# Expert rows through DRAM: indirect dispatch and combine in place of one-hot matmuls, in a two-layer hybrid decoder

**Profiler page.** One profiled execution on the slowest core, in us unless ns is written; L12 is line 12 of the kernel. 1 busy time (PEld: TensorE's weight loads), 2 busy tenths in 40 slices (PEclk: granted clock), 3 DMA queues, 4 the chain that ended last, 5 costly groups with the idle time before them and its releaser, 6 DMA issues.

```text
span 1830.1 us, 25428 instructions
## 1 busy us (share of the span) xinstructions
PE 1803.4 (99%) x9709; PEld 1549.6 (85%) x9709; DVE 1397.3 (76%) x1362; ACT 1068.8 (58%) x926; POOL 21.5 (1%) x37
## 2 busy tenths in 40 slices
PE   8999999999999999989999999999999999999997
PEld 8998888999999988878888888888888888888885
DVE  7677567544457775668989888888898888888987
ACT  5543443534345444436776767677676776776764
POOL 2000000000000000010000000000000000000000
PEclk9999999999999999999999999999999999999999
DMA  6555346455555553457999999999999999999994
GB/s 226 174 161 161 124 153 213 139 184 185 184 154 171 160 161 115 173 198 281 374 345 356 373 332 370 373 327 375 342 356 376 338 360 378 327 371 362 337 378 157
DMA packets 241187, 486.09 MB, mean 266 GB/s; under 512 B 10720, under 2 KB 64096, under 8 KB 241120
## 3 DMA queue, kind: packets, MB, share of 16 engines
q1 hardware_dynamic: 240368, 482.53, 74.2%
q0 software_dynamic: 752, 2.63, 0.4%
HBM read 484.08 MB, written 1.05 MB: 265 GB/s over the span
## 4 chain that ended last, share of the span: by engine, by line
PE 97%; DVE 2%; ACT 1%; issue 0%; DMA 0%; DVEq 0%; ACTq 0%
PE ps L920 29%; PE ps L922 29%; PE ps L921 29%; PE ps L926 6%; PE ps L1290 1%; PE ps L1148 1%; DVE w_lo L1393 0%; PE ps L1099 0%; PE ps L942 0%; PE ps L1127 0%; ACT w_hi L674 0%; PE ps L1040 0%; DMA mem<-in_mem_dram 0%; DVE merged L1701 0%; DVE merged L1704 0%
## 5 line engine op out<-in xcount | busy, mean ns | idle before, releaser
L674 ACT ACTIVATE w_hi<-raw 128x2048 fp32r<-128x2048 f32 x316 | 587.6, 1895 | 99.5 <-PE ps L922 87.7
L1398 DVE TENSOR_TENSOR w_lo<-raw,w_hi 128x2048 fp32r<-128x2048 f32 x192 | 433.7, 2286 | 44.9 <-ACT w_hi L674 44.5
L1393 DVE TENSOR_TENSOR w_lo<-raw,w_hi 128x2048 fp32r<-128x2048 f32 x121 | 277.1, 2292 | 175.2 <-ACT w_hi L674 174.8
L921 PE MATMUL ps<-w_lo,xe_hi 128*128 128x512 f32 x640 | 249.0, 389 | 0.0
L1398 DVE TENSOR_TENSOR w_lo_new<-raw_new,w_hi_new 128x2048 fp32r<-128x2048 f32 x96 | 216.8, 2285 | 21.9 <-ACT w_hi_new L674 21.9
L920 PE MATMUL ps<-xT_hi,w_hi 128*128 128x256 f32 x736 | 211.7, 288 | 0.0
L921 PE MATMUL ps<-xT_lo,w_hi 128*128 128x256 f32 x736 | 208.2, 283 | 0.0
L922 PE MATMUL ps<-xT_hi,w_lo 128*128 128x256 f32 x736 | 208.2, 283 | 0.0
L674 ACT ACTIVATE silu_g<-ps 128x512 f32<-128x512 f32 x67 | 40.0, 598 | 264.9 <-PE ps L922 264.4
L920 PE MATMUL ps<-w_hi,xe_hi 128*128 128x512 f32 x480 | 190.0, 396 | 0.0
L922 PE MATMUL ps<-w_hi,xe_lo 128*128 128x512 f32 x480 | 187.2, 390 | 0.0
(11 more groups left out here) (319 smaller groups left out, 3113.9 us busy)
## 6 DMA issues: line engine op xcount, KB each, us to landing
raw<-in_moe_w_up_dram SPq DMA_DIRECT2D x96, 1024.0 KB, 5.1
raw<-in_moe_w_down_dram SPq DMA_DIRECT2D x80, 1024.0 KB, 5.0
raw<-in_moe_w_gate_dram SPq DMA_DIRECT2D x64, 1024.0 KB, 5.1
raw<-in_w_in_dram SPq DMA_DIRECT2D x62, 1024.0 KB, 5.1
raw_new<-in_moe_w_gate_dram SPq DMA_DIRECT2D x48, 1024.0 KB, 5.1
raw_new<-in_moe_w_down_dram SPq DMA_DIRECT2D x32, 1024.0 KB, 5.0
raw_new<-in_moe_w_up_dram SPq DMA_DIRECT2D x16, 1024.0 KB, 5.2
raw<-in_ffn_w_gate_dram SPq DMA_DIRECT2D x11, 1024.0 KB, 5.2
```

The source lines that it names most:

```text
L674: return eng.activation(dst, src, func, **kw)
L921: eng.matmul(dst, a[0], b[1], start=False, stop=False)
L1393: tt(lo[c % RAW][:, 0:kt * n_], raw[c % RAW][:, 0:kt * n_], hi[c % HI][:, 0:kt * n_].bitcast(f32), ALU.subtract).then_inc(lo_done, 1)
L1398: tt(lo_moe[m % MRAW][:, :], raw_moe[m % MRAW][:, :], hi_moe[m % MHI][:, :].bitcast(f32), ALU.subtract)\
```

**Old kernel.**

- time, median of 3: 1832.16 us (1832.02 to 1837.86)
- profiled execution: its own time, span: 1832.05 us, 1830.1 us
- TensorE busy: 1803.4 us, 99% of the span
- VectorE busy: 1397.3 us, 76%
- ScalarE busy: 1068.8 us, 58%
- GpSimd busy: 21.5 us, 1%
- DMA moved: 486.09 MB, mean 266 GB/s
- chain that ended last: TensorE 97%, VectorE 2%, ScalarE 1%

**Task.**

```python
N_EXPERTS, TOP_K, D_FF_EXPERT = 8, 2, 3584
def _moe_swiglu(u, w_router, wg, wu, wd):
    probs = jax.nn.softmax((ut @ w_router).astype(jnp.float32), axis=-1)
    top_p, top_i = lax.top_k(probs, TOP_K)
    top_p = top_p / jnp.sum(top_p, axis=-1, keepdims=True)
    gates = jnp.sum(jax.nn.one_hot(top_i, N_EXPERTS, dtype=jnp.float32) * top_p[..., None], axis=1).astype(u.dtype)
...
    def block(args):
        xb, gb = args
        h = jax.nn.silu(jnp.einsum('td,edf->tef', xb, wg)) * jnp.einsum('td,edf->tef', xb, wu)
        return jnp.einsum('tef,efd->td', h * gb[..., None], wd)
```

**Change tried.**

- Each token's normed row (x times gain times 1/rms, whole f32) is written by 4 indirect DMAs on GpSimd's queue to a DRAM tensor with 256 rows for each expert, zeroed before. SyncE's queue loads the 128 rows of the next expert, and TensorE transposes them (8 transposes in place of 32 one-hot matmuls).
- The result of each of the first 7 experts is copied from PSUM (not gated) and stored to a second DRAM tensor; 4 indirect DMAs read the two rows of each token back, and VectorE adds them, times their gates, during the last expert. Rows and gates of each choice are worked out on GpSimd.
- `put`, the scatter and a gate on VectorE stay for the last expert; the first expert is still gathered by one-hot matmuls. The last expert stands outside the loop.
- The products of x and gain move from GpSimd to VectorE; the low parts of the rows, the filler matmuls and the splits around the routing are reordered; a memory unit of layer 1 and its transposes move ahead of the dense FFN.

```diff
@@ plan
-            step("unit", c=unit_chunk(mem, c0, form, q), form=form, q=q, to=to, l=l, ex=[], src="mem")
+            if i or not l:
+                mem_unit(l, c0, form, to, q)
...
+            if h and l < L - 1:
+                step("xt", n=3 * (l + 1), src="mem")
...
+        if l < L - 1:
+
+            mem_unit(l + 1, 0, "F", ("km", 0), None)
             step("xt", n=3 * l + 2, src="x")
@@ sync
+                    if more and k == MRAW + 1:
+
+                        eng.wait_ge(m_gath, e * 2 + (r * E * 2 + 2))
+                        eng.wait_ge(dispatched, 16 * 2 * TT)
+                        src = moe_in[S:, :].rearrange("(e s) d -> e s d", s=S)[bass.ds(e, 1), r * P:(r + 1) * P, :]
+                        eng.dma_start(xerow[:, :], src.rearrange("e s d -> (e s) d")).then_inc(xe_loaded, 16)
@@ gpsimd
+            for i in range(E * S // P):
+                eng.dma_start(moe_in[i * P:(i + 1) * P, :], zero).then_inc(zeroed, 16)
+            eng.dma_start(moe_out[(E - 1) * P:E * P, :], zero).then_inc(zeroed, 16)
...
+                    eng.indirect_dma_start(moe_in, bass.IndirectOffsetOnAxis(drow[:, i:i + 1], 0), xg[:, t, :], None)\
+                       .then_inc(dispatched, 16)
...
+            for i in range(2 * TT):
+                eng.indirect_dma_start(ycomb[:, i, :], None, moe_out, bass.IndirectOffsetOnAxis(crow[:, i:i + 1], 0))\
+                   .then_inc(y_back, 16)
@@ scalar
+                    act(yrow[:, :], ps[:, 6:8, :].rearrange("p a b -> p (a b)")).then_inc(y_rows, 1)
+                    eng.wait_ge(y_rows, e + 1)
+                    dst = moe_out.rearrange("(e s) d -> e s d", s=P)[bass.ds(e, 1), :, :]
+                    eng.dma_start(dst.rearrange("e s d -> (e s) d"), yrow[:, :]).then_inc(y_stored, 16)
@@ tensor
-                if a["n"] % 3 == 2:
+                if a["n"] == 3 * L - 1:
                     keep_warm(16)
...
-            keep_warm(8)
+            keep_warm(5)
...
-            def gather(r, e):
-
-                eng.wait_ge(m_pick, e + (r * E + 1))
-                for k in range(KT):
-                    last = mm(ps[:, 2 + k // 4, (k % 4) * P:(k % 4 + 1) * P],
-                              [(v[:, k * P:(k + 1) * P], pick[:, t, :]) for t in range(TT) for v in (xnhi[t], xnlo[:, t, :])])
+            def gather_T(r, e):
+
+
+                eng.wait_ge(xe_loaded, e * 16 + r * E * 16 if r == 0 else e * 16 + (E - 1 + 1) * 16)
+                for k in range(KT):
+                    last = eng.transpose(ps[:, 2 + k // 4, (k % 4) * P:(k % 4 + 1) * P], xerow[:, k * P:(k + 1) * P], ident[:, :])
                 last.then_inc(m_gath, 2)
...
-                if j == 0:
-                    scatter(r, e, 0 if kind == "g" else 1)
...
-                    mm(ps[:, 5, TT * P:TT * P + 2], [(pick[:, t, :], curg[:, t, :]) for t in range(TT)]).then_inc(m_putp, 1)
...
+                elif kind == "u" and j == 1 and alone:
+                    eng.wait_ge(m_pick, own(r, e) + 1)
+                    for t in range(TT):
+                        last = mm(ps[:, 5, t * P:(t + 1) * P], [(pick[:, t, :], identr[:, :])])
+                    last.then_inc(m_putp, 1)
@@ vector
+            def combine(i):
+
+                c, t = i // TT, i % TT
+                eng.wait_ge(y_back, 16 * 2 * TT)
+                stt(x[:, t, :], ycomb[:, i, :], gtok[:, c, t:t + 1], x[:, t, :], ALU.mult, ALU.add).then_inc(m_comb, 1)
+                eng.wait_ge(m_comb, i + 1)
```

More of the change, by code:

```diff
@@ L298, in hybrid_trunk @@
         put = at("put", [P, TT, P], f32r, off=r1 + 17408)
+        xerow = at("xe_rows", [P, D], off=f0 + 28672)
+        yrow = at("y_rows", [P, D], off=r1 + 8192)
+        ycomb = at("y_by_token", [P, 2 * TT, D], off=f0 + 8192)
         gain_f = at("gain_final", [P, D], off=f0 + 24576)
         xnhi = [at(f"x_normed_hi{t}", [P, D], f32r, off=f0 + 16384 + t * D * 4) for t in range(TT)]
-        xnlo = at("x_normed_lo", [P, TT, D], f32r, off=f0 + 8192)
+        xnlo = at("x_normed_lo", [P, TT, D], f32r, off=f0)
         dmask = at("dil_mask", [P, DG, 3 * P])
@@ L369, in hybrid_trunk @@
         cur = at("route_now", [P, TT])
-        curg = at("gate_now", [P, TT, 2], f32r)
-        gs2 = at("slot_gate_parts", [P, 2])
-        gs = at("slot_gate", [P, 1])
+        curg = at("gate_now", [P, TT])
         flag = at("overflow", [P, 1], i32)
+        first_row = at("expert_first_row", [P, TT, E])
+        not_last = at("not_last_expert", [P, TT, E])
+        rowv = at("row_of_token", [P, TT, E])
+        choice = at("choice", [P, 2, TT, E])
+        tree = at("tree", [P, 2, TT, E])
+        out_row = at("row_of_result", [P, TT, E])
+        chosen = at("chosen_rows", [P, 2, TT])
+        drow = at("dispatch_rows", [P, 2 * TT], i32)
+        crow = at("combine_rows", [P, 2 * TT], i32)
+        gtok = at("gates_by_choice", [P, 2, TT])
         assert top[0] <= nc.sbuf_usable_end, (top[0], nc.sbuf_usable_end)
+        moe_in = nc.dram_tensor("moe_rows_in", [E * S, D], f32, kind="Internal").ap()
+        moe_out = nc.dram_tensor("moe_rows_out", [E * P, D], f32, kind="Internal").ap()
         ps = nc.alloc_psum_tensor("ps", [P, 8, HC], f32)
@@ L569, in _, with expert @@
             eng.wait_ge(merged_ready, 4 * L)
-            def experts(r):
[L572 to L585, removed]
+            def expert(r, e, more):
+                for k, (kind, j, part) in enumerate(moe_chunks):
+                    if more and k == MRAW + 1:
[3 more added lines that the diff above has]
+                        eng.dma_start(xerow[:, :], src.rearrange("e s d -> (e s) d")).then_inc(xe_loaded, 16)
+                    eng.wait_ge(chunk_used, e * EC + (NDC + r * E * EC + k - MRAW + 1))
+                    w = {"g": moe_w_gate, "u": moe_w_up, "d": moe_w_down}[kind][0][bass.ds(e, 1)]
+                    if kind == "d":
+                        k0 = 4 * j + 2 * part
+                        src = w[:, k0 * P:(k0 + 2) * P, 0:D]
+                        dst = view(raw_moe[k % MRAW], D, 2)
+                    else:
+                        src = w[:, 4 * part * P:4 * (part + 1) * P, j * HC:(j + 1) * HC]
+                        dst = view(raw_moe[k % MRAW], HC, 4)
+                    eng.dma_start(dst, src.rearrange("e (t p) n -> p (e t) n", p=P))\
+                       .then_inc(moe_loaded[k % MRAW], 16)
@@ L587, in _ @@
+            def experts(r):
+                if r:
+                    eng.dma_start(xerow[:, :], moe_in[P:2 * P, :]).then_inc(xe_loaded, 16)
+                with eng.Fori(0, E - 1) as e:
+                    expert(r, e, True)
+                expert(r, E - 1, False)
             experts(0)
@@ L648, in _ @@
             eng.wait_ge(tr_psum, tr_ht[L - 1][4] + 1)
             eng.dma_start(gain[:, :], norm_ffn[L - 1].partition_broadcast(P)).then_inc(gain_loaded, 16)
[L650 to L659, removed]
             eng.wait_ge(chunk_used, NDC)
             eng.dma_start(gain_f[:, :], norm_final.partition_broadcast(P)).then_inc(gain_f_loaded, 16)
+            n_row = [0]
+            def step(ins):
+                n_row[0] += 1
+                ins.then_inc(row_seq, 1)
+                eng.wait_ge(row_seq, n_row[0])
@@ new lines, in _, with fold @@
+            ptt, pts = eng.tensor_tensor, eng.tensor_scalar
+            def fold(dst, src, op):
+                step(ptt(tree[:, 0, :, 0:4], src[:, :, 0:4], src[:, :, 4:8], op))
+                step(ptt(tree[:, 1, :, 0:2], tree[:, 0, :, 0:2], tree[:, 0, :, 2:4], op))
+                step(ptt(dst.unsqueeze(2), tree[:, 1, :, 0:1], tree[:, 1, :, 1:2], op))
+            eng.wait_ge(route_gates, 1)
+            step(ptt(choice[:, 1, :, :], sel[:, :, :], choice[:, 0, :, :], ALU.subtract))
+            step(ptt(rowv[:, :, :], rowv[:, :, :], choice[:, 1, :, :], ALU.mult))
@@ new lines, in _ @@
+            fold(chosen[:, 1, :], rowv, ALU.add)
+            step(eng.tensor_copy(drow[:, :], chosen[:, 0:2, :].rearrange("p c t -> p (c t)")))
+            eng.wait_ge(rows_ready, TT)
+            eng.wait_ge(zeroed, 16 * (E * S // P + 1))
+            for c in range(2):
+                for t in range(TT):
+                    i = c * TT + t
+                    eng.indirect_dma_start(moe_in, bass.IndirectOffsetOnAxis(drow[:, i:i + 1], 0), xg[:, t, :], None)\
+                       .then_inc(dispatched, 16)
@@ new lines, in _ @@
+            zero_row = (E - 1) * P
+            step(pts(rowv[:, :, :], posm[:, :, :], P - 0.5, None, ALU.is_lt))
+            step(ptt(rowv[:, :, :], rowv[:, :, :], not_last[:, :, :], ALU.mult))
+            step(pts(out_row[:, :, :], first_row[:, :, :], P / S, float(zero_row), ALU.mult, ALU.subtract))
+            step(ptt(out_row[:, :, :], out_row[:, :, :], posm[:, :, :], ALU.add))
+            step(ptt(out_row[:, :, :], out_row[:, :, :], rowv[:, :, :], ALU.mult))
+            for c in range(2):
+                step(ptt(tree[:, 1, :, :], choice[:, c, :, :], geg[:, :, :], ALU.mult))
```

(206 more changed lines are left out.)

132 lines of the change are left out of this document (46 added, 86 removed).

**Predicted.** TensorE was taken to bound the run while the weight stream could follow: about 40 us less work gave 1792 us, and weight waits of about 1 us per expert in seven made it 1799 us, range 1786 to 1820 us.

**Effect.** Run time went down by 1.6%.

The kernel takes 1804.83 us, median of 4 runs (1802.32 to 1806.97), beside 1832.09 us (1831.63 to 1837.86). The ratio is 0.984 with a 95% interval of 0.982 to 0.986: faster by 1.6%. The profiled execution took 1806.97 us with a span of 1805.2 us, the longest of the four.

A forecast was written before the change was run, and what follows sets the result against it.

The forecast's parts named there:

- the part given back: Expert stage: waits for weights at 384 GB/s, about 1 us per expert in seven, raising 1792 us to 1799 us.
- The sum of about 40 us: Whole run: savings from gathers, scatters, small matmuls, the filled gap and dropped fillers add to about 40 us, giving 1792 us.
- 20 us from gathers: Expert stage: seven one-hot gathers of 3.52 us become eight transposes each, about 0.7 us; 7 x 2.8 = 20 us less.
- 14.5 us from scatters: Expert stage: scatter matmuls fall from 72 to 8, at 0.23 us apart; 14.5 us less.
- 2 to 3 us from small products: Seven experts: some 30 small put-transpose and gate-product matmuls at about 0.1 us go; 2 to 3 us less.
- 3 us from the rest: Filling the gap before the dense FFN with a next-layer unit, and dropping filler matmuls, give some 3 us.
- the rival in which the stream is limited to 366 GB/s: Expert stage: weight stream limits an expert to 123 us, leaving only about 10 us gain, 1822 us; no separate chance given.
- 117.5 us for an expert: Expert stage: 42 weight pieces at 2.72 us, 7 x 0.36 us and 0.7 us make an expert's time, needing 384 GB/s.
- routing, dispatch and combine as off the path: Expert stage: GpSimd's routing arithmetic, dispatch and combine have a whole expert or more to finish, so add no time.

**Why the prediction was right in its time, and where its reason for the part given back was wrong.**

The forecast was 1799 us with a range of 1786 to 1820 us; 1804.8 us was measured. The main cause is as forecast. TensorE set the end before the change, and the change takes work from it: in each of the experts behind the first, a gather by 32 one-hot matmuls (3.52 us) became 8 transposes (0.79 us), and 8 scatter matmuls (1.84 us) and the small `put` and gate products (0.36 us) went. An expert's period fell from 123.6 us to 119.2 us. With the 24 gather and 8 scatter matmuls of an expert put back as dead work and all the new transfers kept, the kernel took 1835.0 us, 30 us more than the changed one and no less than the kernel before: in the experts, TensorE's matmuls are the gain.

Step by step:

- **The sum of about 40 us, to 1792 us, came out in its total, and partly by luck.** It had 20 us from gathers, 14.5 us from scatters, 2 to 3 us from small products, 3 us from the rest. The matmuls that went are worth what it said: by their starts 19, 15 and 3 us. With the two losses at the first expert taken away (more filler matmuls at the routing, and the second expert's rows asked for 20 weight pieces later) the kernel measured 1793.9 us, 38 us under the kernel before. But of the 37 us only 30 us arrived in the expert stage, and the stretch ahead of it gave 7.6 us and not 3; the two misses nearly cancel.
- **The term for the rest was put together wrongly.** The 3 us were to come from a filled gap before the dense FFN and from fewer filler matmuls. The filled gap gives about 4 us (with layer 1's memory unit and the 16 fillers before the dense FFN put back: 1808.5 us). The filler matmuls at the routing were no cost that could be saved, and the stretch wanted more of them, two more in all than even the kernel before had: with 9 more before the selection and 2 more before the first gather, the kernel took 1800.5 us, 4.3 us less than the changed one. In the changed kernel TensorE was busy 4.02 of the 6 us from 812 us on, and from 818 to 831 us the granted clock was 0.50, 1.2 GHz; the first gather took 7.1 us at that clock and 3.8 us in the kernel before, whose clock had come back by 826 us. With the added fillers it was busy 5.33 us, the clock stayed at 1.00, 2.4 GHz, and the gather took 3.8 us.
- **The reason for the part given back was wrong.** The forecast put it in the stream of weights: at 384 GB/s it would be at its limit and cost 1 us for each of seven experts. In the steady experts, the second to the seventh, the stream ran at 378 GB/s, and cutting the stores and loads of rows to one row each moved an expert's period by 0.05 us. The stream can do more, too: with the rows asked for later, it moved 396 GB/s over the 100 us from 840 us on while it caught up. By these rows the rival in which the stream is limited to 366 GB/s (1822 us) was wrong as well.
- **Something is given back in the steady experts, at another place and half as large.** TensorE loses 0.5 us an expert in one wait for a low part (what VectorE leaves over of a weight after ScalarE's rounding): ScalarE rounds that weight piece only behind its copy of the expert's result, a wait of 1.0 us for that copy and a table load of 1.28 us (the wait is there with the rows' transfers cut to one row too; nothing was run on ScalarE's copy itself). Behind the last gather TensorE's waits eat up a scatter and its small products, 2 us, and 0.8 us more. Together that is some 6 us, near the forecast's 7 us for a reason that it did not have. Its 117.5 us for an expert were also 1.1 us short because it took 2.72 us for each of 42 weight pieces; they average 2.75 us before the change and 2.76 us after.
- **The larger part given back is one event in the first expert.** The request for the second expert's rows stood in SyncE's queue ahead of the weight pieces and waited for the dispatch, whose chain runs from routing through GpSimd: a wait of 11.2 us, during which no weight piece was asked for. The pieces then came in a bunch; TensorE waited 4.7 us for a low part, and its clock fell to 0.5 until 862 us. With that request moved behind 20 more weight pieces, nothing else changed, the kernel took 1798.6 us, 6.2 us less. The forecast had named routing, dispatch and combine as off the path because they had a whole expert to finish in. That is true of the data, which are needed 100 us later, but not of the queue in which the wait for them stands.
- With more fillers and the later request together the kernel took 1793.9 us, 10.9 us less, so the two losses (4.3 and 6.2 us alone) are independent. With the 6 us above, some 17 us are given back where 7 us were forecast; that the time still missed by only 6 us is owed to the stretch ahead of the experts, which gave more than was put down for it.

By the Trainium skill ("DMA: Bandwidth & Descriptors", Specifications) the limit of HBM for one core is about 358 GB/s, what a stack has divided by two cores. In this case's traces, with one core running, the DMA queues moved more: 378 GB/s over 120 us, 396 GB/s over 100 us.

Not settled: why the stretch behind the last gather is 0.8 us longer after the change although a scatter of 1.8 us is gone from it. The trace shows TensorE waiting 0.9 us for `hidden`, which VectorE began 2.2 us behind the end of the last combine addition (1.28 us), and three waits of about 0.2 us before it; no run was made on it.

**What to carry to other kernels.**

Before a wait is called harmless because its data are needed late, look at which queue it stands in and what is queued behind it: a request is best put into an in-order queue where what it waits for has already come. Here this cost 6.2 us, with the data needed 100 us later. Work taken off the bounding engine came back nearly whole where the stream beside it had room (4.4 of 4.9 us an expert), and a run that puts the same work back as dead matmuls shows that directly; the rest went into the next engine's chain, ScalarE's, which the change had not shortened as much. Filler matmuls that look like waste may hold the clock; whether one is worth its time is read from the granted clock of the stretch behind it.

**What the runs showed of the hardware that was not expected.**

Two of GpSimd's small operations took ten times as long while VectorE ran a subtraction with two SBUF inputs. From the timelines of the kernel after, GpSimd and VectorE:

```profile
827.16 2.20 POOL L726 TENSOR_TENSOR choice<-selected,choice 128x16 f32<-128x16 f32 x1 [12.94 <-DVE choice L1932]
829.45 2.14 POOL L727 TENSOR_TENSOR row_of_token<-row_of_token,choice 128x16 f32<-128x16 f32 x1
831.67 0.20 POOL L721 TENSOR_TENSOR tree<-row_of_token 128x8 f32<-128x8 f32 x1
...
827.00 2.29 DVE L1516 TENSOR_TENSOR w_lo<-raw,w_hi_new 128x2048 fp32r<-128x2048 f32 x1
829.20 2.31 DVE L1516 TENSOR_TENSOR w_lo<-raw,w_hi 128x2048 fp32r<-128x2048 f32 x1
```

Each of the first two GpSimd operations lasts until about the end of one of VectorE's; the third, of half the size and with VectorE idle, takes 0.20 us. With 11 more filler matmuls at the routing, and VectorE idle at that time, the same operation of L727 ran in 0.22 us. That put about 4 us into the chain that ends with the dispatch in the kernel after. By the Trainium skill ("GPSIMD Engine Reference", Key points) GpSimd shares its SBUF interfaces with VectorE and contends with VectorE instructions that have two SBUF inputs; the trace agrees, and 2.20 against 0.20 us is its size here. That this wait lengthened the dispatch is read from the trace; no run took it away.

Stores of zeros beside the weights were free up to an amount: 8.9 MB at one go in the dense FFN left no wait on TensorE, 12.6 MB (seven more stores of 0.5 MB) one of 5.0 us.
